# A streaming encoder layer on eight cores: where the prompt rows are turned and scaled

### What does this kernel compute?

```python
def rmsnorm(x, g):
    xf = x.astype(jnp.float32)
    y = xf * lax.rsqrt(jnp.mean(xf * xf, axis=-1, keepdims=True) + EPS)
    return (y * g.astype(jnp.float32)).astype(x.dtype)

hm = rmsnorm(x, p['g_pre_mix'])
proj = hm @ p['w_in']                     # 2048 x 4104, all float32
qk = causal_conv(proj[..., :o1], ...)     # q, k
v = proj[..., o1:o2]
og = proj[..., o2:o3]
li = proj[..., o3:o4] + p['b_igate']
lf = jax.nn.log_sigmoid(proj[..., o4:o5] + p['b_fgate'])
u = proj[..., o5:]                        # input of the S5
```

### What does the change do?

x is no longer loaded by whole rows but in four blocks of 512 features, each for all 512 prompt rows, and each followed by a weight unit (three units). Partition m of xrow now holds rows 4m to 4m+3. The rows are turned unscaled, 4 transposes by the identity for each block and row group: block 0 before unit 0, and blocks 1, 2 and 3 between the products of units 0, 1 and 2. The squares are summed once all blocks are there; 1/rms of the prompt rows is applied as results leave PSUM (as the scale of the ScalarE copies, and by a product over the rows for the gates). `turn_scales`, `spread_scales` and six small products in `turn_lambdas` bring 1/rms into the layouts that this needs. The 16 stream rows are still scaled by a diagonal. The order of the small inputs, behind the rows and three units, stays.

```diff
+TURNS = {(n, i, 1): [(n + 1, 2 * i), (n + 1, 2 * i + 1)] for n in range(3) for i in range(2)}
+TURNS[0, 1, 1].insert(0, (0, PT))
+TURN_INDEX = {x: i for i, x in enumerate([(0, t) for t in range(PT)] + [x for xs in TURNS.values() for x in xs])}
...
+    rcol = const("rcol", [P, PT + 2])
...
-    xrow = [at(f"xrow{t}", [P, D], M + 8 * KB * t) for t in range(TT)]
-    diag = at("diag", [P, TT, P], M + 40 * KB)
-    junk = [at(f"junk{s}", [P, D], RING + 8 * KB * (RAW1 + s)) for s in range(2)]
+    xrow = at("xrow", [P, PT, D], M)
+    xrow_s = at("xrow_s", [DSEQ, D], M + 32 * KB)
+    diag = at("diag", [DSEQ, DSEQ], M + 40 * KB)
+    junk_act = at("junk_act", [P, 4, T], XT + 12 * T * 4)
+    junk_dve = at("junk_dve", [P, 4, T], XT + 33 * KB + 12 * T * 4)
+    r_row = at("r_row", [1, T], M + 10 * KB)
...
-            for t in range(TT):
-                sp.dma_start(xrow[t][0:ROWS[t], :], x_rows[P * t:P * t + ROWS[t], :]).then_inc(rows_loaded[t], 16)
-            for n in range(RAW1):
-                load(n)
+            for q in range(4):
+                cols = slice(512 * q, 512 * (q + 1))
+                sp.dma_start(xrow[:, :, cols], x_rows[0:SEQ, cols].rearrange("(m t) d -> m t d", t=PT)
+                             ).then_inc(rows_loaded[q], 16)
+                if q < RAW1:
+                    load(q)
+                if q == 0:
+                    sp.dma_start(xrow_s[:], x_rows[SEQ:T, :]).then_inc(rows_loaded[PT], 16)
...
-            def transpose_rows(t):
-
-                pe.wait_ge(diag_ready, t + 1)
-                n = ROWS[t]
-                for q in range(4):
-                    if t >= 2:
-                        pe.wait_ge(tr_lo, 4 * (t - 2) + q + 1)
-                    for k in range(4):
-                        c = 4 * q + k
-                        if t < PT:
-                            m = pe.matmul(psum[:, 4 * (t % 2) + q, P * k:P * k + n], xrow[t][:, P * c:P * (c + 1)],
-                                          diag[:, t, :], start=True, stop=True)
-                        else:
-                            for b in range(2):
-                                m = pe.matmul(psum[64 * b:64 * b + 64, 6, n * c:n * (c + 1)],
-                                              xrow[t][0:n, P * c + 64 * b:P * c + 64 * b + 64], diag[0:n, t, 0:n],
-                                              start=True, stop=True)
-                    if t < PT or q == 3:
-                        m.then_inc(tr_done, 1)
+            def turn_rows_of_x(q, t):
+
+                index = TURN_INDEX[q, t]
+                if t == PT:
+                    pe.wait_ge(diag_ready, 1)
+                    pe.wait_ge(tr_lo, TURN_INDEX[0, 2] + 1)
+                    for c in range(KT):
+                        for b in range(2):
+                            m = pe.matmul(psum[64 * b:64 * b + 64, 1, DSEQ * c:DSEQ * (c + 1)],
+                                          xrow_s[:, P * c + 64 * b:P * c + 64 * b + 64], diag[:],
+                                          start=True, stop=True)
+                    m.then_inc(tr_done, 1)
+                    return
+                if t == 0 or q and t == 2:
+                    pe.wait_ge(rows_loaded[q], 16)
+                if q:
+
+                    pe.wait_ge(tr_lo, (TURN_INDEX[q, t - 2] if t >= 2 else TURN_INDEX[q - 1, t + 2 if q > 1 else t]) + 1)
+                if q == 3 and t == 0:
+                    pe.wait_ge(cdiag_ready, 2)
+                for k in range(4):
+                    m = pe.transpose(psum[:, x_bank(q, t), P * k:P * (k + 1)],
+                                     xrow[:, t, P * (4 * q + k):P * (4 * q + k + 1)], ident[:])
+                m.then_inc(tr_done, 1)
 
...
+                if n < 4 and i == 0:
+                    pe.wait_ge(tr_lo, TURN_INDEX[n, t] + 1)
...
             def turn_rows():
 
                 pe.wait_ge(small_loaded, 16 * N_SMALL)
+                pe.wait_ge(tr_lo, TURN_INDEX[2, 3] + 1)
...
-                pe.wait_ge(chan_ready, 2)
+                pe.wait_ge(chan_ready, 3)
+                for t in range(PT):
+                    pe.matmul(psum[:, 1, 330 + t:331 + t], r_row[:, P * t:P * (t + 1)], ident[0:1, 0:1],
+                              start=True, stop=True)
+                for i, first in enumerate((TQ, T0)):
+                    pe.matmul(psum[0:T - first, 1, 334 + i:335 + i], r_row[:, first:T], ident[0:1, 0:1],
+                              start=True, stop=True)
...
+            def turn_scales():
+
+                pe.wait_ge(diag_ready, 2)
+                pe.wait_ge(chan_ready, 2)
+                for q in range(PT):
+                    m = pe.matmul(psum[0:1, 1, P * q:P * (q + 1)], stat[:, 3, q:q + 1], ident[:],
+                                  start=True, stop=True)
+                m.then_inc(rows_turned, 1)
+
+            def spread_scales():
+
+                pe.wait_ge(s5_state_in, 1)
+                pe.matmul(psum[0:36, 1, :], sel[0:1, 0, 0:36], r_row[:, 0:SEQ], start=True, stop=True
+                          ).then_inc(rows_turned, 1)
...
-                        if (n, i, t) == (0, 0, 1):
-                            transpose_rows(PT)
+                        for x in TURNS.get((n, i, t), ()):
+                            turn_rows_of_x(*x)
+                        if (n, i, t) == (2, 1, 1):
+                            turn_scales()
+                        elif (n, i, t) == (3, 0, 1):
+                            spread_scales()
...
+            x_high(0, 0)
+            hi_half(0, 0)
+            for t in range(1, PT):
+                x_high(0, t)
+            hi_half(0, 1)
+            act.wait_ge(rows_loaded[PT], 16)
+            act.activation(junk_act[0:DSEQ, :, 0:SEQ], xrow_s[:].rearrange("p (a n) -> p a n", a=4), ACT.Square, accum_out=stat[0:DSEQ, 0, PT:TT]
+                           ).then_inc(ssq_ready, 1)
+            x_high(1, 0)
+            x_high(1, 1)
+            act.wait_ge(mean_ready, 1)
+            act.activation(stat[0:DSEQ, 2, PT:TT], stat[0:DSEQ, 1, PT:TT], ACT.Sqrt).then_inc(root_ready, 1)
+            hi(1)
+            x_high(0, PT)
+            x_high(1, 2)
+            x_high(1, 3)
+            for q in range(4):
+                act.wait_ge(rows_loaded[q], 16)
+            for i, t in enumerate((0, 2)):
+                act.wait_ge(ssq_ready, i + 1)
+                act.activation(junk_act[:, :, 0:SEQ], xrow[:, t, :].rearrange("p (a n) -> p a n", a=4), ACT.Square, accum_out=stat[:, 0, t:t + 1]
+                               ).then_inc(ssq_ready, 1)
             hi(2)
+            act.wait_ge(mean_ready, 2)
+            act.activation(stat[:, 2, 0:PT], stat[:, 1, 0:PT], ACT.Sqrt).then_inc(root_ready, 1)
+            for t in range(PT):
+                x_high(2, t)
             act.wait_ge(gate_w_ready, 1)
...
+            for t in range(PT):
+                x_high(3, t)
+            act.wait_ge(rows_turned, 3)
+            act.activation(r_row[:, SEQ:T], sel[0:1, 0, 0:DSEQ], ACT.Copy)
+            act.activation(r_row[:, 0:SEQ].rearrange("o (m q) -> o q m", q=4),
+                           psum[0:1, 1, :].rearrange("o (q m) -> o q m", q=4), ACT.Copy).then_inc(chan_ready, 1)
             hi(4)
...
-                act.activation(k_row[:, t, :] if group == 2 else u_row[:, :, t], psum[:, V_BANK[t], :],
-                               ACT.Copy).then_inc(row_evac, 1)
+                act.activation(k_row[:, t, :] if group == 2 else u_row[:, :, t], psum[:, V_BANK[t], :], ACT.Copy,
+                               scale=rcol[:, t:t + 1] if group == 2 else stat[:, 3, t:t + 1]).then_inc(row_evac, 1)
...
+            x_low(0, 0)
+            lo_half(0, 0)
+            for t in range(1, PT):
+                x_low(0, t)
+            lo_half(0, 1)
+            x_low(1, 0)
+            x_low(1, 1)
+            dve.wait_ge(ssq_ready, 1)
+            mean_of(stat[0:DSEQ, 1, PT:TT], stat[0:DSEQ, 0, PT:TT], D).then_inc(mean_ready, 1)
+            dve.wait_ge(root_ready, 1)
+            after(dve.reciprocal(stat[0:DSEQ, 3, PT:TT], stat[0:DSEQ, 2, PT:TT]))
+            dve.tensor_scalar(diag[:], ident[0:DSEQ, 0:DSEQ], stat[0:DSEQ, 3, PT:TT], None,
+                              ALU.mult).then_inc(diag_ready, 1)
+            lo(1)
+            x_low(0, PT)
+            dve.wait_ge(tr_lo, TURN_INDEX[0, PT] + 1)
+            for part, src in enumerate((xt_hi, xt_lo)):
+                dve.tensor_copy(xs[:, :, 2 * DSEQ * part:2 * DSEQ * (part + 1)].rearrange("p k (a n) -> p k a n", a=2),
+                                src[:, :, SEQ:].rearrange("p (k a) n -> p k a n", a=2)).then_inc(xs_ready, 1)
+            x_low(1, 2)
+            x_low(1, 3)
+            for q in range(4):
+                dve.wait_ge(rows_loaded[q], 16)
+            for t in (1, 3):
+                x = xrow[:, t, :].rearrange("p (a n) -> p a n", a=4)
+                after(dve.scalar_tensor_tensor(out=junk_dve[:, :, 0:SEQ], in0=x, scalar=1.0, in1=x,
```

(78 more changed lines are left out.)

### Where does the old version spend its time?

How to read it: one execution, slowest core, us unless ns; L and a number is a source line. 1 busy time by engine, 2 the same in 40 slices (tenths; PEclk the granted TensorE clock), 3 DMA queues, 4 the chain that set the end, 5 groups by cost and what they waited for, 6 DMA issues and landing times.

```text
span 923.7 us, 12452 instructions; the slowest of 8 cores (910.8 to 923.7 us)
## 1 busy us (share of the span) xinstructions
PE 866.2 (94%) x4954; PEld 615.7 (67%) x4954; DVE 615.1 (67%) x754; ACT 516.3 (56%) x705; POOL 247.9 (27%) x340
## 2 busy tenths in 40 slices
PE   5899999999999979998899899999899999899995
PEld 5799989877777757674557666666565655555553
DVE  3653223433277598843987888898788888778875
ACT  5551413533463433434967578776766677766664
POOL 0004903693299799970010000000000000000001
PEclk9899999999999999999999899999999999999999
DMA  8752322233322476839799999999999999999992
GB/s 239 136 95 47 69 48 69 70 92 93 115 73 65 95 134 117 157 121 309 250 267 348 336 311 339 345 349 329 339 343 349 336 335 344 336 334 346 346 341 105
DMA packets 62908, 204.86 MB, mean 222 GB/s; under 512 B 17149, under 2 KB 19409, under 8 KB 48690
## 3 DMA queue, kind: packets, MB, share of 16 engines
q1 hardware_dynamic: 59878, 199.86, 70.6%
q0 software_dynamic: 800, 3.09, 1.2%
q10 hardware_dynamic: 2172, 1.12, 0.5%
HBM read 202.21 MB, written 1.83 MB: 221 GB/s over the span
## 4 chain that ended last, share of the span: by engine, by line
PE 70%; DMA 13%; DVE 10%; ACT 4%; issue 2%; POOL 0%; POOLq 0%; ACTq 0%; DVEq 0%
PE psum L1226 27%; PE psum L735 23%; DMA raw<-in_w_down 6%; PE psum L707 4%; PE psum L746 4%; DVE lo L1716 3%; DVE lo L1703 3%; DMA raw<-in_w_gate 3%; DMA c_old<-in_state_mlstm_c 2%; ACT hi L1283 2%; PE psum L759 2%; PE psum L1239 1%; PE psum L829 1%; PE psum L818 1%; PE psum L841 1%
## 5 line engine op out<-in xcount | busy, mean ns | idle before, releaser
L1716 DVE TENSOR_TENSOR lo<-raw,hi 128x1024 fp32r<-128x1024 f32 x320 | 358.9, 1167 | 78.7 <-ACT hi L1283 77.8
L1283 ACT ACTIVATE hi<-raw 128x1024 fp32r<-128x1024 f32 x320 | 306.9, 1009 | 126.4 <-PE psum L1226 65.4
L1703 DVE SCALAR_TENSOR_TENSOR lo<-raw,g_col,hi 128x512 fp32r<-128x512 f32 (+1 forms) x96 | 108.3, 1171 | 104.5 <-ACT hi L1267 59.0
L1226 PE MATMUL psum<-hi,ht_hi 128*80 128x512 f32 x352 | 140.5, 399 | 8.8 <-ACT sg L1661 4.8
L735 PE MATMUL psum<-hi,xt_hi 128*128 128x512 f32 x320 | 134.5, 420 | 8.3 <-DVE lo L1703 8.3
L1226 PE MATMUL psum<-lo,ht_hi 128*80 128x512 f32 x352 | 139.1, 395 | 0.0
L1226 PE MATMUL psum<-hi,ht_lo 128*80 128x512 f32 x352 | 138.7, 394 | 0.0
L735 PE MATMUL psum<-lo,xt_hi 128*128 128x512 f32 x320 | 129.4, 404 | 0.0
L735 PE MATMUL psum<-hi,xt_lo 128*128 128x512 f32 x320 | 129.3, 404 | 0.0
L2323 POOL TENSOR_TENSOR xres<-xres,mix 80x512 f32<-80x512 f32 x3 | 4.2, 1406 | 396.4 <-DVE mix L2135 396.4
L735 PEld LDWEIGHTS psum<-hi,xt_hi 128*128 128x128 f32 x320 | 76.6, 239 | 22.5 <-issue 6.6
(11 more groups left out here) (398 smaller groups left out, 1164.2 us busy)
## 6 DMA issues: line engine op xcount, KB each, us to landing
raw<-in_w_down SPq DMA_DIRECT2D x44, 1024.0 KB, 32.4
raw<-in_w_in SPq DMA_DIRECT2D x64, 512.0 KB, 5.6
raw<-in_w_gate SPq DMA_DIRECT2D x32, 1024.0 KB, 26.7
raw<-in_w_up SPq DMA_DIRECT2D x32, 1024.0 KB, 28.6
raw<-in_w_out SPq DMA_DIRECT2D x16, 1024.0 KB, 19.4
raw<-in_w_gate SPq DMA_DIRECT2D x16, 768.0 KB, 26.0
raw<-in_w_up SPq DMA_DIRECT2D x16, 768.0 KB, 25.0
xrow<-in_x_rows SPq DMA_DIRECT2D x4, 1024.0 KB, 11.5
```

Source lines behind the costliest of these rows:

```text
L1226: m = pe.matmul(psum[0:TO, bank + c, :], rows[rp], w[wp][:, 512 * c:512 * (c + 1)], start=(k == 0 and wp == 0 and rp == 0 and (stage != "d ...
L1283: act.activation(hi_of(n)[:, half], raw_of(n)[:, half], ACT.Copy).then_inc(hi_ready, 1)
L1703: m = dve.scalar_tensor_tensor(out=lo_of(n)[:, cols], in0=raw_of(n)[:, cols], scalar=g_col[:, k:k + 1], in1=hi_of(n)[:, cols].bitcast(F32) ...
L1716: dve.tensor_tensor(lo_of(n)[:, half], raw_of(n)[:, half], hi_of(n)[:, half].bitcast(F32), ALU.subtract).then_inc(lo_ready, 1)
```

### What were the times without the change?

| | before |
|---|---|
| time, median of 3 runs (range) | 927.06 us (925.84 to 927.47) |
| time of the profiled execution | 925.54 us |
| its span, slowest core (all cores) | 923.7 us (910.8 to 923.7) |
| TensorE busy | 866.2 us (94%) |
| VectorE busy | 615.1 us (67%) |
| ScalarE busy | 516.3 us (56%) |
| chain that ended last, share of TensorE / DMA / VectorE / ScalarE | 70% / 13% / 10% / 4% |
| moved by DMA | 204.86 MB, mean 222 GB/s |

### What was expected?

TensorE was taken to set the pace from 31 to beyond 300 us. With the early start lost, 0.5 us later turn_rows, 2.1 transposes, 3.3 clock, about 1 scale products and about 1 waits made 8 us slower: 935 us, range 922 to 941.

### Faster or slower?

Slower: a run takes 0.84% more time than it did.

The changed kernel took 933.80 us (933.07 to 936.11, 4 runs) beside 926.84 us for the kernel before: 1.0084 times, with a 95% interval of 1.0066 to 1.0101, so 7 us slower. On another chip it was 934.10 beside 925.29 us, 1.0093 (1.0069 to 1.0118).

What follows compares the result with a forecast made beforehand.

Steps and rivals of the forecast that it cites:

- The early start: Unit 0 starts once one block and half a unit are there, at about 15 us instead of 31.08.
- The loads slow down: x in 2 KB pieces at 190 GB/s takes 22.1 us instead of 14.4; everything queued behind moves by 7.7 us.
- TensorE was to idle for over 10 us ahead of turn_rows: TensorE idles over 10 us before turn_rows, which waits for all small inputs and starts at about 63.6 us.
- The waits behind turn_rows: Waits behind the late small inputs (cdiag, block 3), estimated to add about 1 us.
- Four groups of transposes in unit 2: Four of the twelve groups of four transposes fall in unit 2 and add 2.1 us, at 0.128 us per transpose.
- Scale products: The small scale products add about 1 us, an estimate.
- Low clock: After the wait ahead of turn_rows TensorE's clock is low, 3.3 us; the kernel before had already paid this ahead of turn_rows.
- some 8 us: Gain from removing 16.4 us of scaling turns and starting unit 0 early, with transposes costing 6.1 us, before meeting small inputs.
- The other side: Small inputs paced by their own issue land by 50 us; kernel ends at 920 us; chance of faster 0.22.

### Why was the prediction right in its outcome, and which of its steps were not?

**Outcome.** Forecast were 935 us (922 to 941) and a loss of 8 us; measured were 933.80 us and a loss of 7.0. In the large the reason given was right: most of the early start is lost in waits behind it, and the added products come on top. Where and why it is lost was not as said, and that the sum came within 1 us is luck: turn_rows, said to start 0.5 us late, started 4.0 us early, and the waits behind it, put at 1 us, were 5.2. The main cause of the slowdown is idle time of TensorE: two waits that it did not have before, for PSUM banks 6 and 7 inside unit 2 (mean 5.2 us; ScalarE had not yet copied the S5 matrix out of them into cdiag) and for the last of the 20 small inputs at turn_rows (up to 5.8 us). With ScalarE's copies and the splits of x's block 3 moved forward, and no work left out, the first wait was gone and the kernel fell from 934.1 to 929.7 us (the kernel before: 925.3); with the gate weights also loaded first of the small inputs, both were gone and it took 927.3 beside 926.2. The same order of loads alone left the kernel before as it was (926.5 beside 926.2).

**The early start.** Said: unit 0 at about 15 us instead of 31. Measured: 15.8 in the mean of the cores instead of 30.3.

**The loads slow down (the step that missed most).** Said: x in 2 KB pieces flows at 190 GB/s instead of 292, so everything queued behind it comes 7.7 us later, turn_rows starts half a microsecond later than before, and the early start is lost there. Measured: the delay was there at the head of the small inputs and not at their end. The first of the 20 was issued at 24.1 us in the mean of the cores instead of 15.9, the last at 48.1 instead of 45.4, 2.7 us later: issuing them took 24.0 us instead of 29.5. SyncE's first and last issue of them, on core 1 of the kernel before and on core 6 of the changed one:

```profile
16.20 2.02 SPq L618 DMA_DIRECT2D rows_in<-in_w_conv  x1
...
45.76 0.39 SPq L618 DMA_DIRECT2D gate_w<-in_w_in  x1
```

```profile
24.71 0.90 SPq L624 DMA_DIRECT2D rows_in<-in_w_conv  x1
...
48.14 0.39 SPq L624 DMA_DIRECT2D gate_w<-in_w_in  x1
```

With x in 8 KB pieces again they were issued at 15.9 and 45.0. VectorE read the last one at 57.6 us in the mean instead of 55.5, and turn_rows started 4.0 us earlier than before, not 0.5 later. The prediction moved the whole group by the delay of the bytes ahead of it; why the group was then issued faster was not tried. The rate was too low as well: 198 to 234 GB/s over the eight cores from 3 to 14 us. The 190 GB/s had been read from a stretch of weights with a few small pieces among them, and was taken for the price of any 2 KB piece; why x's pieces flowed better than the weights' was not tried. The Trainium skill (DMA: Bandwidth & Descriptors, section Specifications) gives 512 bytes as the least transfer for line rate. Here loads in 2 KB pieces had 198 to 234 GB/s where loads in 8 KB pieces had 277 to 313, so in this kernel's traces the rate still rises above that size, and the measurement decides.

**TensorE was to idle for over 10 us ahead of turn_rows.** Measured: at most 5.8 us there (mean 2.0), and 3.5 us in the mean for x's blocks and their splits, earlier. The time between first product and turn_rows grew by 10.4 us all the same: those 5.5 us, 4.2 us for eight groups of four transposes (1.04 us for two groups), and the rest in pieces.

**The waits behind turn_rows (under-sized).** Said: about 1 us for cdiag and block 3. Measured: 3.8 to 7.4 us on each core, mean 5.2. The order on ScalarE (unit 3, table load, sines, then the copies) was in the kernel before; that a turn in unit 2 would now need the banks behind it was seen, and its price was guessed instead of added up. This miss and that of turn_rows cancel: the stretch from turn_rows to gate_rows grew by 12.2 us (28.8 against 16.6), which with the 4.0 us gained before it gives 8.1.

**The small terms.** Four groups of transposes in unit 2: said 2.1 us, measured 2 x 1.04 at full clock. The price of 0.128 us was read from 128 records that were 64 products with the diagonal (0.257 us each); a transpose by the identity is one record, so it fitted, which the prediction did not work out. Scale products: said 1 us, measured 2.2 before gate_rows (1.03 for turning the scales, 1.2 in turn_lambdas) and 1.04 in unit 3. Low clock: said 3.3 us, measured 2.7, as 23.6 less 20.9: from turn_rows to gate_rows TensorE was busy for 23.6 us in the mean of the cores, at a granted clock of 0.82 to 0.94, and the same stretch with the clock at 1.00 and no waits took 21.0 us (core 6 of the kernel with both waits removed), which is 16.6 + 2.1 + 2.2. The "some 8 us" to be won by the start alone fit the shorter turning (16.4 less 2.1 and 6.1); by the start times (31.1 to 15, less 6.1) it would be 10. Neither is in the sum.

**The other side.** The strongest way to a faster kernel was said to be small inputs that are paced by their own issue and land by 50 us. In part they were so paced (an 8.2 us later first issue, a 2.7 us later last one), but VectorE read the last at 54.1 to 61.4 us. Putting them on GpSimd's queue from the start removed their wait, but TensorE then waited 7.0 to 10.5 us for x's block 1 and reached gate_rows at 91.0 us in the mean, later than with the change alone (86.5).

**Open.** The last 1.1 us, with both waits removed: gate_rows then starts 0.7 us sooner than in the kernel before, and of what comes behind it only the spread product in unit 3 (1.04 us) is known.

### What carries over to other kernels?

When work is moved forward, list what the engine meets next with its time of arrival, and for each buffer or PSUM bank that the moved work now takes, who frees it and what stands in front of that on its engine: here a copy of 2.4 us, free to run at 65 us, ran at 71.9 us and held up an engine that had never needed it so soon. A delay at the head of a queue is not the delay at its end: here 8.2 us for the first small input were 2.7 us for the last. A start that is 14.5 us earlier is worth only what the last needed load allows. And the slowest core sets the time: with the copies moved forward the mean core reached gate_rows 1.1 us late and the slowest 5 us late, behind a wait of 5.6 us for one small load.

### What did the runs show of the hardware?

- The small input in 32-byte pieces (64 KB) was issued last of 20, at 48.1 us on core 6, and there at 60.6 us, with the DMA engines only half busy (share 0.49 from 46 to 60 us). Issued first in its group instead, it took the wait at turn_rows from up to 5.6 us to under 0.3 us on every core, with the same bytes and the last issue 3.5 us later.
- SyncE issued the 20 small inputs behind some 7.5 MB of x and weights (an estimate from the sizes) in 29.5 us where x came in whole rows, and in 24.0 us where it came in blocks and they began 8.2 us later. One issue of 256 KB took it 8.0 and another 3.1 us in the kernel before.
- The same small inputs on GpSimd's queue were issued by 17 us instead of 45 to 50, but the DMA engines are shared: from 5 to 30 us SyncE's queue moved 4.08 MB instead of 5.15 on core 4. TensorE then waited 7.0 to 10.5 us for x's block 1 in the changed kernel; in the kernel before unit 0 started at 42.7 and 41.3 us on two cores (mean without the move 30.3), and on the others TensorE waited 4.4 to 13.4 us inside it.
- Behind the two waits the granted clock was 0.50 and 0.61 on core 6; with the waits removed it was 1.00 from turn_rows to gate_rows there.
- The wait for the last small input varied from 0 to 5.8 us between cores that run the same program. The spans of the cores were 910.8 to 923.7 us before and 918.8 to 934.3 after; that the wider spread comes from this wait is not shown (core 4, without it, had 932.0 us).
